# The samples' score maximum over 128 partitions, taken through TensorE and VectorE in place of a GpSimd all-reduce

**Profiler page.** How to read it: one execution, slowest core, us unless ns; L and a number is a source line. 1 busy time by engine, 2 the same in 40 slices (tenths; PEclk the granted TensorE clock), 3 DMA queues, 4 the chain that set the end, 5 groups by cost and what they waited for, 6 DMA issues and landing times.

```text
span 1564.6 us, 27884 instructions
## 1 busy us (share of the span) xinstructions
PE 1338.0 (86%) x9968; PEld 1244.1 (80%) x9968; DVE 923.7 (59%) x1496; ACT 601.0 (38%) x1023; POOL 218.6 (14%) x176
## 2 busy tenths in 40 slices
PE   6999979977586579999989999798876747799998
PEld 5999979966374279999889999797764635799996
DVE  4766355485655656664476654655756555666633
ACT  4665453233000255444456544533320003554444
POOL 1000010023332330000110000200333322200000
PEclk9999989967687599999989999899566967999998
DMA  6565564354462244655655556463445513355553
GB/s 217 177 195 157 169 191 130 102 159 136 145 189 69 70 133 150 186 166 153 184 155 187 170 153 178 127 192 106 135 143 158 166 37 108 108 181 181 156 167 99
DMA packets 286119, 234.15 MB, mean 150 GB/s; under 512 B 19899, under 2 KB 282019, under 8 KB 286057
## 3 DMA queue, kind: packets, MB, share of 16 engines
q1 hardware_dynamic: 286056, 233.37, 49.0%
HBM read 228.65 MB, written 5.37 MB: 150 GB/s over the span
## 4 chain that ended last, share of the span: by engine, by line
PE 75%; DVE 18%; issue 3%; ACT 2%; DMA 1%; SPq 0%; DVEq 0%; POOL 0%; POOLq 0%; ACTq 0%
PE ps L1403 19%; PE ps L1404 19%; PE ps L1405 19%; PE ps L1602 2%; DVE wlo L902 2%; PE ps L1700 2%; DVE s L1126 2%; DVE nlo L949 2%; PE ps L1547 1%; PE ps L1699 1%; DVE yt L932 1%; PE ps L1550 1%; PE ps L1516 1%; PE ps L1690 1%; ACT whi L591 1%
## 5 line engine op out<-in xcount | busy, mean ns | idle before, releaser
L1403 PE MATMUL ps<-nhi,whi 128*128 128x264 f32 x1936 | 561.3, 290 | 46.1 <-DVE nlo L949 35.6
L902 DVE TENSOR_TENSOR wlo<-raw,whi 128x1024 fp32r<-128x1024 f32 (+2 forms) x376 | 394.7, 1091 | 275.2 <-ACT whi L591 274.8
L1404 PE MATMUL ps<-nlo,whi 128*128 128x264 f32 x1936 | 555.6, 287 | 0.0
L1405 PE MATMUL ps<-nhi,wlo 128*128 128x264 f32 x1936 | 554.8, 287 | 0.0
L1403 PEld LDWEIGHTS ps<-nhi,whi 128*128 128x128 f32 x1936 | 372.0, 192 | 53.1 <-DVE nlo L949 28.7
L591 ACT ACTIVATE whi<-raw 128x1024 fp32r<-128x1024 f32 (+2 forms) x376 | 336.9, 945 | 190.2 <-PE ps L1405 113.3
L1404 PEld LDWEIGHTS ps<-nlo,whi 128*128 128x128 f32 x1936 | 372.1, 192 | 0.2
L1405 PEld LDWEIGHTS ps<-nhi,wlo 128*128 128x128 f32 x1936 | 370.1, 191 | 0.0
L1403 PE MATMUL ps<-hhi,whi 128*128 128x264 f32 x704 | 203.1, 288 | 9.1 <-DVE hlo L919 9.1
L1405 PE MATMUL ps<-hhi,wlo 128*128 128x264 f32 x704 | 202.2, 287 | 0.0
L1404 PE MATMUL ps<-hlo,whi 128*128 128x264 f32 x704 | 201.8, 287 | 0.0
(11 more groups left out here) (326 smaller groups left out, 1479.3 us busy)
## 6 DMA issues: line engine op xcount, KB each, us to landing
raw<-in_ffn_gate_dram SPq DMA_DIRECT2D x44, 1024.0 KB, 5.3
raw<-in_ffn_up_dram SPq DMA_DIRECT2D x44, 1024.0 KB, 5.4
raw<-in_ffn_down_dram SPq DMA_DIRECT2D x64, 704.0 KB, 4.5
raw<-in_w_in_dram SPq DMA_DIRECT2D x24, 1024.0 KB, 5.7
kslot<-in_cache_fox_k_dram SPq DMA_DIRECT2D x128, 128.0 KB, 2.6
vslot<-in_cache_fox_v_dram SPq DMA_DIRECT2D x128, 128.0 KB, 2.4
raw<-in_w_out_dram SPq DMA_DIRECT2D x8, 1024.0 KB, 5.2
kslot<-in_state_swa_k_dram SPq DMA_DIRECT2D x32, 128.0 KB, 2.6
```

Source lines behind the costliest of these rows:

```text
L902: tt2(wlo[s][:, a:b], raw[s][:, a:b], whi[s][:, a:b].bitcast(F32), ALU.subtract).then_inc(S(f"w_lo{s}"), 1)
L1403: mm(out, wh, hi_, start=first, stop=False)
L1404: mm(out, wh, lo_, start=False, stop=False)
L1405: return mm(out, wl, hi_, start=False, stop=last)
```

**Timings so far.**

| what | value |
|---|---|
| time, median of 3 runs | 1558.7 us (1556.23 to 1560.24) |
| the profiled execution's own time, its span | 1566.43 us, 1564.6 us |
| PE, DVE, ACT, POOL busy | 86%, 59%, 38%, 14% of the span |
| granted TensorE clock, mean of the run | 0.883 |
| chain that ended last, by engine | PE 75%, DVE 18%, issue 3%, ACT 2%, POOL 0% |
| L873 PARTITION_ALL_REDUCE | x8, 392 to 467 ns each |
| GpSimd idle behind each of them, first layer | 6.81, 7.80, 7.71, 7.83 us |
| L1219 DVE product of two SBUF tiles, 128x256, nothing on GpSimd | 0.42 us |
| kslot loads, issue to landing | 2.6 us |

**Reference program.**

```python
def fox_attend(q, k, v, cum_k, cum_q, q_pos):
    '''q (N, Tq, H, D), k/v (N, Tk, H, D), cum_k (N, H, Tk), cum_q (N, H, Tq), q_pos (Tq,).'''
    s = jnp.einsum('nqhd,nkhd->nhqk', q, k, preferred_element_type=jnp.float32) * HEAD_DIM ** -0.5
    s = s + cum_q[..., :, None] - cum_k[..., None, :]
    k_pos = jnp.arange(k.shape[1])
    s = jnp.where(k_pos[None, :] <= q_pos[:, None], s, -jnp.inf)
    p = jax.nn.softmax(s, axis=-1)
    return jnp.einsum('nhqk,nkhd->nqhd', p.astype(v.dtype), v)

...
# mix_sample, for the eight samples
    o_b = fox_attend(qb, kb_all, vb_all, cum_t, cum_t[:, :, past:], pos)
```

**Change tried.** The all-reduce on GpSimd goes. TensorE transposes `pmax` into 16 rows of PSUM bank 7 (`turn_max`), VectorE takes the maximum of each row and multiplies it into a 16x16 diagonal (`sample_top`), and TensorE multiplies a matrix of ones with the diagonal (`spread_max`), which puts the 16 maxima into every partition of PSUM; `sample_shift` reads them from there. For pair 1 the shift moves behind the scaling of `tok` (`v_n`).

```diff
@@ -270,7 +270,7 @@
         gb = place("gb", [P, 2])
         s13 = place("s13", [P, 4, NPAGE, H])
         pmax = place("pmax", [P, 2, 2, H])
-        pmax_all = place("pmax_all", [P, 2, 2, H])
+        top = place("top", [16, 17])
         oms = place("oms", [OROWS, B // 2, GW])
         gin = place("gin", [P, P])
         v_own = scratch("v_own", 2 * (GW + 1), [B, 2, GW + 1])
@@ -868,10 +868,6 @@
                             pool.wait_ge(S("s_red"), V("s_red", 2 * b))
                         tt_(prod[:, 0:NPG, :], kslot[:, i, 0:NPG, :], q_bc[:, i, GW:512].unsqueeze(1).broadcast_to([P, NPG, GW]), ALU.mult).then_inc(S("prod"), 1)
                         tt_(prod[:, NPG:NKT, :], kslot[:, i, NPG:NKT, :], q_bc[:, i, 0:GW].unsqueeze(1).broadcast_to([P, CACHE_T, GW]), ALU.mult).then_inc(S(f"k_used{i}"), 1)
-                        if i == 1:
-                            pool.wait_ge(S("s_max"), V("s_max", use + 1))
-                            pool.partition_all_reduce(pmax_all[:, :, :, :].rearrange("p a m h -> p (a m h)"),
-                                                      pmax[:, :, :, :].rearrange("p a m h -> p (a m h)"), P, RMAX).then_inc(S("s_max_all"), 1)
 
                     pool.wait_ge(S("st"), V("st", 1))
                     tt_(squares[0], otok[:, 0, :], otok[:, 0, :], ALU.mult).then_inc(S("o_sq"), 1)
@@ -1143,10 +1139,17 @@
                         red(pmax[:, :, 0, :], two[:, :, 0:FOX_PG, :].rearrange("p i g h -> p i h g"), AX.X, ALU.max)
                         red(pmax[:, :, 1, :], two[:, :, FOX_PG:NPAGE, :].rearrange("p i g h -> p i h g"), AX.X, ALU.max).then_inc(S("s_max"), 1)
 
+                    def sample_top(j):
+
+                        dve.wait_ge(S("max_turned"), V("max_turned", j + 1))
+                        ch(red(top[:, 16:17], ps[0:16, 7, 384:512], AX.X, ALU.max))
+                        tt2(top[:, 0:16], C("ident", 16)[:, 0:16], top[:, 16:17].broadcast_to([16, 16]), ALU.mult).then_inc(S("max_diag"), 1)
+
                     def sample_shift(j):
 
                         u = 2 * (j % 2)
                         dve.wait_ge(S("s_max_all"), V("s_max_all", j + 1))
+                        pmax_all = ps[:, 7, 384:400].rearrange("p (i m h) -> p i m h", i=2, m=2)
                         two = s13[:, u:u + 2, :, :]
                         tt2(two[:, :, 0:FOX_PG, :], two[:, :, 0:FOX_PG, :], pmax_all[:, :, 0, :].unsqueeze(2).broadcast_to([P, 2, FOX_PG, H]), ALU.subtract)
                         tt2(two[:, :, FOX_PG:NPAGE, :], two[:, :, FOX_PG:NPAGE, :],
@@ -1194,6 +1197,7 @@
                     dve.memset(small[64:96, 0:1], 1.0)
                     ch(tt2(cv[0:64, 7, :], cv[0:64, 8, :], cv[0:64, 8, :], ALU.mult))
                     red(small[0:64, 0:1], cv[0:64, 7, :], AX.X, ALU.add).then_inc(S("mix_ss"), 1)
+                    sample_top(0)
                     attend_out(0, 256)
                     sample_shift(0)
                     dve.wait_ge(S("mix_r"), V("mix_r", 1))
@@ -1246,12 +1250,13 @@
                     dve.wait_ge(S("kq_turned"), V("kq_turned", 2))
                     dve.tensor_copy(kqT[:, 0:2, :, P:L], ps[:, 6, :].rearrange("p (k a n) -> p k a n", k=2, a=2))
                     dve.tensor_copy(kqT[:, 2, :, P:L], ps[:, 7, 0:256].rearrange("p (a n) -> p a n", a=2)).then_inc(S("kq_dve"), 1)
-                    sample_shift(1)
+                    sample_top(1)
 
                     dve.wait_ge(S("mix_r"), V("mix_r", 3))
                     for t in range(NT):
                         ins = stt(tok[:, t, VD:VD + GW], tok[:, t, VD:VD + GW], small[:, 24 + t:25 + t], gv[:, :], ALU.mult, ALU.mult)
                     ins.then_inc(S("v_n"), 1)
+                    sample_shift(1)
                     stt(smp[:, VD:VD + GW], smp[:, VD:VD + GW], small[0:B, 26:27], gv[0:B, :], ALU.mult, ALU.mult).then_inc(S("gmlp_v"), 1)
                     dve.wait_ge(S("gmlp_v"), V("gmlp_v", 1))
                     od = smp_o[:, 768:1024].rearrange("p (h d) -> p h d", h=H)
@@ -1288,6 +1293,8 @@
                             dve.wait_ge(S(f"y_mm{t}"), V(f"y_mm{t}", k + 1))
                             m = C(f"level{b}").unsqueeze(1).broadcast_to([P, H, P])
                             tt2(h4(ys[:, t, :]), h4(ps[:, 3 * t, :]), m, ALU.mult).then_inc(S(f"ys{t}"), 1)
+                        if k in (1, 5):
+                            sample_top(2 if k == 1 else 3)
                         for t in range(NT):
                             dve.wait_ge(S(f"z_mm{t}"), V(f"z_mm{t}", k + 1))
                             dve.wait_ge(S("tm_act"), V("tm_act", 2))
@@ -1580,6 +1587,16 @@
                             ins = mm(o1, ptr[:, 2, hs], v(1), start=False, stop=True)
                         ins.then_inc(S("o_mm"), 1)
 
+                    def turn_max(j):
+
+                        pe.wait_ge(S("s_max"), V("s_max", j + 1))
+                        tr(ps[0:16, 7, 384:512], pmax[:, :, :, :].rearrange("p i m h -> p (i m h)"), ident).then_inc(S("max_turned"), 1)
+
+                    def spread_max(j):
+
+                        pe.wait_ge(S("max_diag"), V("max_diag", j + 1))
+                        mm(ps[:, 7, 384:400], C("ones", 16), top[:, 0:16], start=True, stop=True).then_inc(S("s_max_all"), 1)
+
                     def sample_values(j):
 
                         pe.wait_ge(S("s_exp"), V("s_exp", j + 1))
@@ -1620,7 +1637,9 @@
                         mm(v3(dec)[:, :, 0:NPG - s], ones, v3(lfs)[:, :, s:NPG], start=False, stop=False, skip_group_check=True)
                     mm(dec, C("ones", B), sqt[0:B, 256:512], start=False, stop=True).then_inc(S("dec_mm"), 1)
                     turn_p(0)
+                    turn_max(0)
                     values(0, VB_)
+                    spread_max(0)
 
                     pe.wait_ge(S("rope"), V("rope", 2))
                     pe.wait_ge(S("ck_dve"), V("ck_dve", 1))
@@ -1649,6 +1668,9 @@
                                 ins = tr(ps[:, (4, 6)[t] + n // 4, (n % 4) * P:(n % 4 + 1) * P], src[:, a * P:(a + 1) * P], ident)
                         ins.then_inc(S("kq_turned"), 1)
 
+                    pe.wait_ge(S("kq_dve"), V("kq_dve", 1))
+                    turn_max(1)
+                    spread_max(1)
                     pe.wait_ge(S("v_n"), V("v_n", 1))
                     pe.wait_ge(S("o_att"), V("o_att", 2))
                     for t in range(NT):
@@ -1689,6 +1711,8 @@
                                 hs = slice(h * P, (h + 1) * P)
                                 ins = mm(ps[:, 3 * t, hs], at_[:, t, hs], tm[:, t, hs], start=True, stop=True)
                             ins.then_inc(S(f"y_mm{t}"), 1)
+                        if k in (1, 5):
+                            turn_max(2 if k == 1 else 3)
                         for t in range(NT):
                             pe.wait_ge(S(f"ys{t}"), V(f"ys{t}", k + 1))
                             if k == 0 and t == 0:
@@ -1699,6 +1723,8 @@
                                     mm(ps[:, 3 * t + 1, hs], tt[:, t, hs], ys[:, t, hs], start=True, stop=True)
                                 ins = mm(ps[:, 3 * t + 2, hs], ys[:, t, hs], tt[:, t, hs], start=True, stop=True)
                             ins.then_inc(S(f"z_mm{t}"), 1)
+                        if k in (1, 5):
+                            spread_max(2 if k == 1 else 3)
                         if k == 2:
                             sample_values(2)
                     nl = len(LEVELS)
```

More of the change, by code:

```diff
@@ L134 @@
     "k_used1": 4, "kb": 1, "kk_mm": 2, "kq_act": 2, "kq_dve": 1, "kq_turned": 2, "ks_mm": 1, "lev0": 6, "lev1": 6, "lf_sb": 2,
-    "lf_turned": 1, "logf_in": 16, "logf_pre": 1024, "mix_r": 5, "mix_ready": 8, "mix_ss": 5, "mixed": 3, "mm_done0": 77,
+    "lf_turned": 1, "logf_in": 16, "logf_pre": 1024, "max_diag": 4, "max_turned": 4, "mix_r": 5, "mix_ready": 8, "mix_ss": 5, "mixed": 3, "mm_done0": 77,
     "mm_done1": 77, "n_hi": 24, "n_ready": 24, "o_att": 2, "o_hi": 8, "o_mm": 2, "o_sq": 2, "o_turned": 8, "oc_in": 16,
```

**Predicted.** The mixing stage was taken as bound by a chain of waits between VectorE and TensorE, with slack on GpSimd. Terms -4.1, +3.6 and +8.8 us sum to +8.3 us, 1567 us; 1566 us was taken, range 1556 to 1571 us.

**After the run.** New time over old: 1.0088, so slower.

The changed kernel took 1571.76 us (median of 6 runs, 1570.38 to 1581.86) against 1558.30 us (6 runs, 1556.23 to 1563.11): a ratio of 1.0088, 95% interval 1.0068 to 1.0108, slower by 13.5 us. In a second session on another chip it took 1571.79 us (4 runs) against 1557.57 us (13 runs), 1.0091 (1.0064 to 1.0118).

A forecast was written before the change was run, and what follows sets the result against it.

The forecast's parts named there:

- a gain of 4.1 us: Mixing stage: GpSimd's 7 to 8 us hold behind the all-reduce goes and its products move; about -4.1 us together.
- a collision of GpSimd with VectorE: Third sample: GpSimd's earlier products shut out VectorE's two-SBUF product L1181, which releases TensorE; +4.4 us a layer, +8.8 us.
- added work: Cost on the mixing-stage chain: maximum and diagonal 0.7 us, pair 1's round trip 0.9, solve 0.2; +3.6 us in all.
- the largest term: The third sample's earlier GpSimd products shutting out VectorE's product L1181 for the 4.5 us of L869; +8.8 us.
- the case that it comes in one layer only: The shut-out of L1181 may hit one layer only, its start order hanging on 0.1 us; 1566 taken instead of 1567 us.
- VectorE's product kb_n<-proj,kb_n: Two-SBUF product at L1312, 2.01 us beside GpSimd's L877, about 0.42 us alone; gain of 1.6 us in each layer.
- The squares of q and k: VectorE product at L1211, like the one at L1312; gain of some 0.9 us, in the first layer only.
- the round trip of pair 1: VectorE, TensorE, VectorE ahead of L1253, on which TensorE waits; cost of 0.9 us a layer.
- the solve: A spreading matmul in the solve costs 0.2 us a layer.
- The strongest way to the other side: L1181 gets in before GpSimd in both layers and pair 0's copy hides in waits for ScalarE; time ends at 1556 us.
- the copy of pair 0: The first pair's copy, behind the row maximum and diagonal (0.7 us on the chain), might hide in waits for ScalarE.

**Why the prediction was off in size.**

The forecast was 1566 us, slower, from a gain of 4.1 us, 8.8 us for a collision of GpSimd with VectorE and 3.6 us for added work. Measured were 1571.76 us against 1558.30 us, slower by 13.5 us and 0.8 us beyond the range. The direction and the largest term held. The step that failed is the term for the added work, 3.6 us in both layers: in the profiles it is 9.5 us, 5.1 us of work and 4.4 us of a lower TensorE clock, for which the prediction had put down nothing. The whole times agree: with the collision gone and all else kept the kernel was still 3.1 us (by the ratio, 0 to 6.1) to 4.5 us (by the medians) over before, and 4.3 us of gain stand against it, which makes about 8 us.

- **The main cause of the slowdown is that the change lets GpSimd start the third sample's products earlier, 0.07 us ahead of a small VectorE product of two SBUF tiles, which then waits for the whole of GpSimd's 4.5 us instruction.** It took 0.40 us before and 4.69 us after, in both layers, and TensorE waits for it. With this one product moved 4 us ahead in VectorE's list and everything else of the change kept, the kernel took 1562.11 us against 1571.79 us on the same chip, 9.7 us of the loss of 14.2 us there. In the profiles the collision is 7.4 us, 3.5 us in the first layer and 3.9 us in the second; the rest of the 9.7 us stands mostly ahead of the place and is not explained. With GpSimd's all-reduce merely put behind those products in the kernel before, and nothing added, it took 1.0082 times the time of before, about as much as the whole change; 6.5 us of that kernel's profile are falls of TensorE's clock later in the stage, which may or may not belong to it. The prediction had 8.8 us for the collision. It also took off 1 us for the case that it comes in one layer only; it came in both.

- The Trainium skill (page "SBUF — State Buffer", section "SBUF: two separate sides") says that GpSimd and a VectorE instruction with two SBUF inputs (this one only against a GpSimd instruction that reads SBUF), or in a mode that uses two ports, take one port pair as an exclusive lock, and whichever starts first holds it for its whole instruction. The trace agrees: 4.69 us behind a GpSimd instruction of 4.50 us that began 0.07 us earlier. Two VectorE copies that read PSUM, begun 0.1 and 0.7 us behind such a GpSimd instruction of 4.51 us in the kernel with the moved product, kept their 0.67 and 0.54 us.

- **The gain**, 4.1 us from GpSimd no longer standing still behind the all-reduce, was right in sum. VectorE's product kb_n<-proj,kb_n went from 2.01 and 1.96 us (1.50 and 1.73 us in a second profile) to 0.43 and 0.42 us and gave 1.07 and 1.30 us on the chain in that pair. The squares of q and k gave 1.00 and 0.95 us, in both layers. Together 4.3 us. Against the first profile, from which the forecast was read, the squares gave 0.97 us in the first layer only, as forecast, and the sum is 4.1 us.

- **The added work** was put at 1.8 us a layer. The starts of VectorE's instructions slip by 4.8 us in the first layer and 4.7 us in the second where it stands: 1.15 and 0.74 us from the decay copy to the first attention's output (two new VectorE instructions, 0.27 + 0.16 us, and a slower tail of TensorE's matmuls), 1.29 us in both layers to the copy of the turned q and k (the spreading matmul of the first pair, 0.60 us, stands there, and the forecast had nothing for it), 1.6 us in both layers in the scores, 0.61 and 0.71 us in the round trip of pair 1 (forecast 0.9), 0.19 and 0.35 us in the solve (forecast 0.2). About 2.2 us a layer of this (1.6 in the scores, 0.6 of the 1.29) is TensorE's granted clock, which falls from 2.4 to 1.2 GHz before the scores, so that twelve score products take 3.49 us instead of 1.90 and eight transposes 1.97 us instead of 1.04. The one layer of the kernel before that had the lower clock there lost the same 2.2 us. The rest, 2.5 to 2.6 us a layer, is the work itself. The prediction took the clock to stay as it was. With the all-reduce put back on GpSimd beside the new path, so that GpSimd's timing is as before and only the added work is left, the kernel took 1.0056 times the time of before, 8.7 us. The gain, the collision and the added work come to 11.0 us in the mixing stages once small steps back of 0.3 and 1.4 us, not traced, are taken off; 2.9 us more stand ahead of the stages in that pair of profiles, and no run explains them.

- **The terms don't add.** The kernel with only the all-reduce put behind the products loses 0.82%, the one with the added work alone 0.56%, together 1.38%; the whole change loses 0.88%. The gain does not close this gap, since both of these kernels already hold most of it: their squares of q and k took 0.68 or 0.69 us in both layers, and their products kb_n<-proj,kb_n 0.42 and 1.19 us in the one and 0.89 and 1.43 us in the other. The profiles show two things that are counted too often. In each of the two kernels the clock has fallen before the scores, and in the changed kernel that happens only once in a layer: 4.4 us, or 0.28%, are in the sum twice. And the 6.5 us of later falls of the clock stand in the profile of the reordered kernel alone. The intervals of the ratios are 0.2 to 0.3% wide to each side, so how the rest divides stays open.

- The strongest way to the other side that was named was an end at 1556 us, with VectorE's product getting in first in both layers and the copy of pair 0 hidden in waits for ScalarE. Moving that product ahead made the first half real, and the kernel ended at 1562.11 us. The second half did not come, and the added work was dearer than that way allowed: the copy started 0.4 us later behind the row maximum and the diagonal, and TensorE waited for it before and after (1.38 and 1.40 us idle).

**What to carry to other kernels.**

An engine with slack is not free to move. Before lifting a wait of GpSimd, list which VectorE instructions with two SBUF inputs (or SBUF copies) will meet its long instructions at the new place, and put those that others wait for ahead of the trigger; here one reordered line was worth 9.7 us. Then count added small steps on a chain that VectorE and TensorE pass to each other at both levels of TensorE's clock. And take a second profile where the first one's execution lies 8 us off the median: here it showed the scores at the higher clock in both layers of the kernel before, where the first profile had them so in one.

**What the runs showed of the hardware.**

- GpSimd's all-reduce is recorded with 0.39 to 0.47 us, and the subtraction that needs it does not wait (in the first layer of the kernel before it started at 411.37 without idle time of VectorE, the all-reduce at 410.66). Yet the next GpSimd instruction starts 7.3 to 8.2 us after its start in six of the eight cases of the kernel before; the other two waited for a DMA. In the kernel with the all-reduce put back it was the same (374.92 to 382.27). The Trainium skill (page "Perfetto Trace Analysis", section "GPSIMD Engine Instruction") advises to time GpSimd by start-to-start spacing rather than by the recorded span; here the trace agrees, 0.47 us against 7.35 us.
- Two instructions with one SBUF input that write SBUF were shut out as well: with GpSimd's products held until the small product was done, a copy of 96 columns took 1.38 us in place of 0.20, and a scaling of 128x256 (conv_t<-proj,cwt) in the second layer of the changed kernel 4.60 us in place of 0.35. VectorE's sums over prod (2.28 us, with 1.3 us of it beside a GpSimd product) and its instructions that read PSUM kept their time.
- Being shut out was harmless where VectorE would have waited. In the changed kernel the product otok<-otok,tok met the fifth sample's products and took 3.96 and 4.27 us instead of 0.69; VectorE's idle time behind it shrank from 4.80 to 1.10 us in the first layer, and the next output of the samples was no later for it: it stood 9.54 us behind the kernel before, and v_n ahead of it 10.07 us.
